# Step inputs and half of the state scan moved into the last key job, own steps dealt anew

## The diff under test

The step inputs are all done in the last window jobs (from the end of job 4 to the end of job 5), where before three of eight came among the `m` steps. The first half of the scan (parts 0 to 3) runs in window steps 44 to 47; the second half runs at `m` steps 5, 6, 9 and 10 (before: 8, 9, 10 and 12), and the carries at 12 and 13 (before: 13 and 14). Own steps of m0 to m2 are dealt 4, 5, 4, 3 instead of 0, 5, 5, 6 (in another alignment in m0). The sums are evicted three steps after their last step. Buffers are exchanged: `u_ring`, `m2_ring`, `k_cos`, `k_sin` and `k_rot` lie elsewhere, and both halves of the scan use one pair of temporaries. Waits follow the new places.

```diff
@@ lay_steps
             if m < 3:
-                first = 0 if m == 0 else 1
-                add_owns((2 * m + 6, 2 * m + 7), ((), (0, 1, 2, 3, 4), (5, 6, 7, 8, 9), (10, 11, 12, 13, 14, 15), ())[i + 1 - first])
+                add_owns((2 * m + 6, 2 * m + 7), ((0, 1, 2, 3), (4, 5, 6, 7, 8), (9, 10, 11, 12), (13, 14, 15))[i])
@@ tables
-WINDOW_AT = {window_at(n): j for j, n in enumerate((18, 19, 21, 23, 25, 27, 29, 30))}
-M3_AT = {window_at(n): j for j, n in enumerate((31, 32, 33, 34, 35, 36, 37, 38))}
-TURN_AT = {window_at(n): j for j, n in enumerate((20, 21, 23, 26, 27, 29, 30, 31))}
-STEP_IN_AT = {t: j for j, t in enumerate([window_at(n) for n in (43, 44, 45, 46, 47)] + [nth("m", 1), nth("m", 2), nth("m", 3) - 3])}
+WINDOW_AT = {window_at(n): j for j, n in enumerate((18, 19, 21, 23, 25, 27, 28, 29))}
+M3_AT = {window_at(n): j for j, n in enumerate((30, 31, 32, 33, 34, 35, 36, 37))}
+TURN_AT = {window_at(n): j for j, n in enumerate((21, 22, 23, 26, 27, 29, 30, 31))}
+STEP_IN_AT = {t: j for j, t in enumerate([window_at(39) + 3] + [window_at(n) for n in range(41, 48)])}
@@
-SCAN_AT = {nth("m", n): parts for n, parts in ((2, (0,)), (4, (1,)), (5, (2,)), (6, (3,)), (8, (4,)), (9, (5,)), (10, (6,)), (12, (7,)),
-                                               (13, (8, 9, 10, 11)), (14, (12, 13, 14, 15)))}
-CARRIES_AT = nth("m", 13)
-SUMS_AT = {after("m", 0): 0, after("m", 1) + 6: 1, after("m", 2) + 6: 2, V_STEPS[0]: 3}
+SCAN_AT = {**{window_at(44 + n): (n,) for n in range(4)},
+           **{nth("m", n): parts for n, parts in ((5, (4,)), (6, (5,)), (9, (6,)), (10, (7,)), (12, (8, 9, 10, 11)), (13, (12, 13, 14, 15)))}}
+CARRIES_AT = nth("m", 11)
+SUMS_AT = {after("m", m) + 3: m for m in range(3)} | {V_STEPS[0]: 3}
@@ load_step_inputs
-                    pool.wait_ge(u_stored, 16 * 16)
+                    pool.wait_ge(u_stored, 12 * 16)
...
+                if j == 4:
+                    pool.wait_ge(u_stored, 16 * 16)
@@ ScalarE take_sums, before the sums of m2
-                    act.wait_ge(half_scanned, 1)
-                    act.wait_ge(lags_stored, 16)
-                    act.wait_ge(k_own_ready, 1)
+                    act.wait_ge(half_scanned, 2)
+                    act.wait_ge(step_in_full, 8)
@@ TensorE, before window job 5
-                        pe.wait_ge(own_taken, own_order(2))
+                        pe.wait_ge(state_act, 4 * step_inputs_before(t))
@@ TensorE, first step of job 5: bank 3 last, and only it waits for own job 2
+                if job == 5 and i == 0:
+                    order = [(k, n) for k in range(2) for n in range(3)] + [(k, 3) for k in range(2)]
...
+                    if job == 5 and i == 0 and (k, n) == (0, 3):
+
+                        pe.wait_ge(own_taken, own_order(2))
@@ TensorE step_inputs
-                kind, job = sums_at(t)
-                if kind == "k":
-                    pe.wait_ge(u_taken, 4)
-                elif job == 0:
-                    pe.wait_ge(kz_ready, PAST)
-                else:
-                    pe.wait_ge(mt_lo_ready, 4 * job)
+                pe.wait_ge(u_taken, 4 if sums_at(t)[0] == "k" else 3)
```

More of the change, by code:

```diff
@@ L350, in build_program @@
             small[:, n, :] for n in range(16)]
-        k_cos = at("k_cos", S5 + 37376, [P, 2 * HEADS, HALF_QK])
-        k_sin = at("k_sin", S5 + 39424, [P, 2 * HEADS, HALF_QK])
-        k_rot = at("k_rot", S5 + 41472, [P, QK])
+        k_cos = at("k_cos", UR, [P, 2 * HEADS, HALF_QK])
+        k_sin = at("k_sin", UR + 2048, [P, 2 * HEADS, HALF_QK])
+        k_rot = at("k_rot", UR + 4096, [P, QK])
         state = at("state", S5, [P, CHUNKS, 2, 32])
-        u_own = at("u_own", S5 + 49152, [P, GROUPS + 1, OWN_CHUNKS])
+        u_own = at("u_own", S5 + 49664, [P, GROUPS + 1, OWN_CHUNKS])
         kz_lo = at("kz_lo", KZ, [P, PAST, QK], F32R)
@@ L361, in build_program @@
               for m, pair in enumerate(((X, X + 8192), (X + 32768, X + 40960), (S5 + 32768, S5 + 40960), (X + 16384, X + 49152)))]
-        u_ring = at("u_ring", UR, [P, 2, 8, CHUNKS])
-        m2_ring = at("m2_ring", UR + 8192, [P, 2, 8 * P])
+        u_ring = at("u_ring", UR + 8192, [P, 2, 8, CHUNKS])
+        m2_ring = at("m2_ring", S5 + 41472, [P, 2, 8 * P])
         k_own = at("k_own", RS + 2048, [P, QK])
         tree_t0, tree_t1 = at("tree_t0", S5 + 33280, [P, 32, 2, 16]), at("tree_t1", S5 + 37376, [P, 32, 2, 16])
-        half_t0, half_t1 = at("half_t0", UR, [P, 32, 2, 16]), at("half_t1", UR + 4096, [P, 32, 2, 16])
         carries = at("carries", UR, [P, 30, 2, 32])
@@ L969, in take_m2 @@
                     act.wait_ge(m2_stored, 16 * j)
-                else:
-                    act.wait_ge(k_rotated, 4)
-                    act.wait_ge(kz_ready, 4)
                 for stage, part in zip((m2_stage[:, 0:6 * P], m2_stage[:, 6 * P:8 * P]), turned_parts(bank, 0, P)):
@@ L1061, in keep_carries @@
                 act.wait_ge(half_scanned, 2)
+                act.wait_ge(k_own_ready, 1)
                 A.activation(carries[:, 0:14], state[:, 7:PAST_CHUNKS:8], ACT.Copy).then_inc(carries_kept, 1)
@@ L1318, in scan_part @@
                         if half == 0:
-                            dve.wait_ge(k_own_ready, 1)
                             dve.wait_ge(scan_factors_ready, 1)
+                            for stored in m3_stored:
+                                dve.wait_ge(stored, 4 * 16)
                         else:
+                            dve.wait_ge(half_scanned, 1)
                             dve.wait_ge(step_in_full, 8)
@@ L1324, in scan_part @@
                     level, first, pairs = ((0, 0, 32), (0, 64, 32), (1, 1, 32), (2, 3, 16))[part]
-                    carry(state, ((tree_t0, tree_t1), (half_t0, half_t1))[half], level, first, 1 << level, pairs,
+                    carry(state, (tree_t0, tree_t1), level, first, 1 << level, pairs,
                           slice(16 * half, 16 * half + 16), half_scanned if n % 4 == 3 else None)
@@ L1356, in take_k @@
                 if b == 6:
-                    for stored in m3_stored:
-                        dve.wait_ge(stored, 4 * 16)
-                    dve.wait_ge(m2_stored, 8 * 16)
+                    dve.wait_ge(u_stored, 16 * 16)
                 rotate(psum[:, bank, :].rearrange("p (g d) -> p g d", d=HALF_QK), k_cos, k_sin, k_rot[:, :], b, k_rotated)
```

## What the kernel has to compute

```python
CHUNK, S5_GROUP, S5_STATE = 64, 16, 64
h = rms_norm(x, norm_pre)
u_s, z_s, q, k, v, z_r, gl_s, gl_r = split(h @ w_in)          # x is 1024 x 2048, all float32
y_s = s5_mixer(u_s, ...) * silu(z_s)                          # a diagonal complex scan over the 1024 rows
y_r = retention(q, k, v) * silu(z_r)                          # chunkwise, 8 heads, decays
m   = sigmoid(gl_s) * (y_s @ w_proj_s5) + sigmoid(gl_r) * (y_r @ w_proj_ret)
out = x + rms_norm(m @ w_out, norm_post)

def s5_mixer(u, ...):                                         # u as 64 groups of 16
    bu = u @ B                                                # complex, 64 states per group
    xr, xi = associative_scan(x_t = a * x_{t-1} + bu_t)
    y = xr @ C_re - xi @ C_im + d * u
    g = gelu(y); return g * sigmoid(g @ w_glu + b_glu)
```

## Where the time went without the edit

| | before |
|---|---|
| median time, 3 runs | 766.0 us (764.71 to 822.73) |
| the profiled execution's own time | 759.64 us |
| its span (slowest core, core 2) | 757.8 us |
| spans of the 8 cores | 742.9 to 757.8 us |
| TensorE busy | 710.4 us (94%) |
| VectorE busy | 526.4 us (69%) |
| ScalarE busy | 414.3 us (55%) |
| DMA | 192.06 MB, mean 253 GB/s |

### Its profile

The page is one execution under the profiler, slowest core; times in us unless marked ns, Lnnn a source line. Parts: engine busy times, 40 slices in busy tenths (PEclk is TensorE's granted clock), DMA queues, the critical chain, the costliest instruction groups (busy, mean ns, idle before and its releaser), DMA issues.

```text
span 757.8 us, 9267 instructions; the slowest of 8 cores (742.9 to 757.8 us)
## 1 busy us (share of the span) xinstructions
PE 710.4 (94%) x3522; PEld 579.4 (76%) x3522; DVE 526.4 (69%) x562; ACT 414.3 (55%) x510; POOL 128.5 (17%) x236
## 2 busy tenths in 40 slices
PE   8999999999799899999979989979988999989995
PEld 5888877888688787888858868768766887777863
DVE  4542599595498786343687796896993255979976
ACT  4564753534133553497848845636563346757764
POOL 4888880000000000110100000000411000102100
PEclk9999999999999999999999999999999999999999
DMA  8689656579269989879895947749796869999993
GB/s 258 230 266 298 238 176 204 187 221 255 86 173 300 310 266 315 284 262 301 274 342 159 303 154 217 255 165 317 206 318 238 250 202 320 335 322 340 329 329 133
DMA packets 71373, 192.06 MB, mean 253 GB/s; under 512 B 23456, under 2 KB 23584, under 8 KB 71072
## 3 DMA queue, kind: packets, MB, share of 16 engines
q1 hardware_dynamic: 62144, 162.19, 67.9%
q0 software_dynamic: 6016, 21.40, 8.8%
q10 hardware_dynamic: 3168, 7.87, 2.6%
HBM read 174.13 MB, written 17.30 MB: 253 GB/s over the span
## 4 chain that ended last, share of the span: by engine, by line
PE 60%; DVE 17%; DMA 15%; ACT 4%; issue 3%; ACTq 0%; SPq 0%; DVEq 0%; POOL 0%; POOLq 0%
PE psum L1613 18%; PE psum L1615 17%; PE psum L1614 17%; DMA raw<-in_wstream 7%; DVE rests L1198 4%; DMA raw<-in_xrow 3%; DMA more_raw<-in_wstream 2%; PE psum L1823 2%; PE psum L1845 2%; ACT heads L921 2%; DMA raw<-in_xT 2%; DMA m_ring<-m3d 1%; DVE mt L1412 1%; DVE state L1184 1%; DVE state L1300 1%
## 5 line engine op out<-in xcount | busy, mean ns | idle before, releaser
L1198 DVE TENSOR_TENSOR rests<-raw,heads 128x1024 fp32r<-128x1024 f32 x224 | 268.3, 1222 | 167.8 <-ACT heads L921 166.1
L921 ACT ACTIVATE heads<-raw 128x1024 fp32r<-128x1024 f32 x224 | 233.4, 1051 | 209.1 <-PE psum L1615 104.5
L1613 PE MATMUL psum<-heads,x_hi 128*128 128x512 f32 x360 | 145.5, 404 | 14.3 <-DVE rests L1198 12.5
L1614 PE MATMUL psum<-heads,x_lo 128*128 128x512 f32 x360 | 142.4, 395 | 0.0
L1615 PE MATMUL psum<-rests,x_hi 128*128 128x512 f32 x360 | 142.1, 395 | 0.0
L1613 PE MATMUL psum<-x_hi,heads 128*128 128x512 f32 x256 | 102.2, 399 | 3.0 <-DVE rests L1198 1.9
L1615 PE MATMUL psum<-x_lo,heads 128*128 128x512 f32 x256 | 100.5, 392 | 0.0
L1614 PE MATMUL psum<-x_hi,rests 128*128 128x512 f32 x256 | 100.5, 392 | 0.0
L1613 PEld LDWEIGHTS psum<-heads,x_hi 128*128 128x128 f32 x360 | 68.7, 191 | 33.9 <-DVE rests L1198 16.0
L1615 PEld LDWEIGHTS psum<-rests,x_hi 128*128 128x128 f32 x360 | 68.8, 191 | 14.9
L1614 PEld LDWEIGHTS psum<-heads,x_lo 128*128 128x128 f32 x360 | 68.9, 191 | 13.3
(11 more groups left out here) (242 smaller groups left out, 1023.0 us busy)
## 6 DMA issues: line engine op xcount, KB each, us to landing
raw<-in_wstream SPq DMA_DIRECT2D x208, 512.0 KB, 6.9
more_raw<-in_wstream SPq DMA_DIRECT2D x32, 512.0 KB, 18.0
raw<-in_xrow SPq DMA_DIRECT2D x28, 512.0 KB, 6.1
raw<-in_xT SPq DMA_DIRECT2D x16, 512.0 KB, 5.9
turned<-u_stage SPq DMA_DIRECT2D x16, 256.0 KB, 5.9
m2d<-m_stage ACTq DMA_DIRECT2D x8, 512.0 KB, 3.0
m3d<-m_stage POOLq DMA_DIRECT2D x8, 512.0 KB, 9.1
u_ring<-turned POOLq DMA_DIRECT2D x8, 512.0 KB, 8.5
```

What stands on the lines that cost most here:

```text
L921: A.activation(heads[:, n % HEADS_RING, 0:tiles, :], src[:, 0:tiles, :], ACT.Copy).then_inc(head_ready, 1)
L1198: V.tensor_tensor(rests_of[raw_place(e)][:, 0:tiles, :], src[:, 0:tiles, :], hi[:, 0:tiles, :], ALU.subtract).then_inc(rest_ready, 1)
L1613: T.matmul(bank, a_hi, b_hi, start=first, stop=False)
L1614: T.matmul(bank, a_lo, b_hi, start=False, stop=False)
```

## Timing with the edit

Change in run time: -3.1%.

| | before | after |
|---|---|---|
| median time | 766.48 us | 741.81 us |
| the profiled execution's own time | 759.64 us | 741.15 us |
| its span (slowest core) | 757.8 us | 739.4 us |
| mean span of the 8 cores | 750.2 us | 732.5 us |
| TensorE busy | 710.4 us | 705.0 us |

The ratio of the times is 0.9689, with a 95% interval of 0.9640 to 0.9737: the kernel is 3.1% faster. The two profiled executions differ by 18.5 us and the medians by 24.7 us, since the profiled execution of before was shorter than its timed runs (764.7 us and more). What follows accounts for the 18 us of the traces; no trace shows where the other 6 us lie. Kernels are compared by the ratios of their timed executions, without those in which the cores of one die ran at a lower clock.

The account below looks back on a forecast made before the run. TensorE is busy 94% of the span, so only its idle time and the clock can give gains. 6 + 1.5 + 2.4 + 2.5, about 12 us, less 3 us gives -9 us: 757 us, range 747 to 768.

Parts of the forecast that it names:

- The sums: Stretches around 450, 490 and 550 us: moving scan parts and spreading own steps recovers about 6 of 11.3 us idle.
- 1.5 us of clock: In those same three stretches: a higher granted clock brings 1 to 2 us, entered as 1.5.
- the step inputs' wait of 2.4 us: Last step inputs no longer sit behind the last key blocks, so TensorE's 2.4 us wait goes.
- ran the ring dry: Every scan part, about 5 us of VectorE, that falls among own steps empties the ring of split tiles.
- the scan moved out: Four scan parts, some 20 us of VectorE, move into the last window steps, where VectorE is busy 7 of 20 us.
- the even deal: Own steps, about 1.2 us of VectorE per tile, are spread more evenly; part of the 6 us idle recovered.
- The outputs' first table: Carries scanned two steps earlier, so this table, loaded after the scan, needs no wait: up to 3.3 us, entered as 2.5.
- crowded transfers and new waits: Window steps get busier, transfers already at 0.92 of the DMA engines' time, new tile waits likely: 3 us taken off.
- The strong way to the other side: Step inputs' 1 MB loads crowd the k job's weight stream, scan delays key blocks; loss exceeds the sums' gain, about 770 us.

## Looking back

### Why the prediction was wrong

It forecast 757 us, 9 us less than before, with a range of 747 to 768; measured were 741.8 us, a ratio of 0.969. The direction was right. The main cause of the outcome is that three separate losses of TensorE went, of which the forecast sized one too low, left one out and expected one to go for a wrong reason. By the means over the cores, in the traces: the sums took 12.3 us less (beside the 5.3 us of step inputs that only moved), the window jobs 6.1 us less, the stretch from the sums to the outputs 5.8 us less, and the k job took back 6.8 us. That is 17.4 us; the medians differ by 24.7 us, and the other 6 to 7 us are in no trace, since the profiled execution of before was that much shorter than its timed ones. By the traces alone the change would have ended near 748 us, just inside the range, with two steps of the forecast still wrong.

- **Left out: the new places of the windows.** The forecast had no term for them. TensorE waits three times for a window that VectorE has just begun to build, 5.5 us on the profiled core, the second largest wait in the view of the whole span from which the forecast took the others; and the diff builds the last two windows a step ahead of their turns. The new places of windows, turns and output tables alone, put into the kernel before, shortened the window jobs from 182.2 to 175.1 us and gave a ratio of 0.987. The waits were 4.3 to 6.0 us per core; a lower clock behind one of them, on five of the eight cores, made it 6 to 7 us.
- **The sums: right mechanism, sized too low.** Predicted were 6 of 11.3 us idle in three stretches of 20 us, 1.5 us of clock, and the step inputs' wait of 2.4 us, together 9.9 us. The third of these stretches, a burst of carry scans at 550 us, lies already behind the sums. Measured: idle in the sums fell from 11.0 to 2.1 us, and the sums by 12.3 us, the rest of it by a higher clock (0.98 to 0.99 on the mean). The three stretches held 11.3 us of idle time, where the profiled core idled 19 us in all from the first sum to the last output matmul.
- **Not every scan part ran the ring dry.** The forecast said that each part that falls among own steps does. Before, TensorE waited for `rests` over 1 us only twice in the sums of core 3, each time behind two parts in adjacent steps. The rows show the first: two parts with one tile's rest between them hold VectorE for 11 us.

```profile
435.92 1.22 DVE L1295 TENSOR_TENSOR tree_t<-state,scan_re 128x1024 f32<-128x1024 f32 x1
...
440.83 1.23 DVE L1198 TENSOR_TENSOR rests<-raw,heads 128x1024 fp32r<-128x1024 f32 x1
441.97 1.22 DVE L1295 TENSOR_TENSOR tree_t<-state,scan_re 128x1024 f32<-128x1024 f32 x1
...
446.88 3.50 DVE L1198 TENSOR_TENSOR rests<-raw,heads 128x1024 fp32r<-128x1024 f32 x3
...
448.16 0.79 PE L1613 MATMUL psum<-heads,x_hi 128*128 128x512 f32 x1 [3.14 <-DVE rests L1198]
```

- **What did it in the sums was only in part what the forecast named.** It named the scan moved out and the even deal. In the changed kernel with the old deal alone the sums lost 3.4 us. With the whole scan back and the carries late they lost 2.1 us, and 4.1 us against the changed kernel with only the carries late. With deal and scan both old they lost 6.5 us. Another 7.5 us stay gone even then, and no run isolates them: that kernel differs from the kernel before with the new places in that the step inputs and their evictions have left the sums (ScalarE is busy 87.4 us there instead of 100.5), and in waits and buffers that came with it. Of these the 2.4 us wait for the key blocks is seen in the trace; the rest is argued, not shown. Half of them came back in the k job, 3.8 us longer.
- **The outputs' first table: the step failed.** The forecast took 2.5 us from loading the first table earlier. The wait that it read, 3.3 us, was never for that table. Before, on the profiled core, TensorE starts the output matmuls at 572.0 us and waits 3.3 us at 579.5 us for the second table; the load of this one stands in the queue behind a load that needs VectorE's copies of the scanned states. After, the first table is loaded at 526.9 instead of 554.0 us on core 1, but the second only behind those copies, at 547.7 us, and the wait remains: 2.1 us on the mean of the eight cores where it was 2.9. The carries were moved less than the forecast had it, too: kept two steps earlier, but scanned only one. What shortened this stretch by 5.8 us was the end of a wait for `rests` at its start (2.5 to 3.4 us on every core, behind the burst of carry scans) and the clock behind it, 0.95 to 0.97. That a gain came in this place is thus luck for the term of 2.5 us. Putting the carries back to their late place did not bring the wait for `rests` back, but cost this stretch 4.1 us through another, for the copied states (1.8 to 3.7 us on the eight cores).

```profile
579.47 0.43 PE L1928 MATMUL psum<-m,u_own 128*32 128x128 f32 x8 [3.31 <-DMA m_ring<-m3d]
```

- **The k job: a cost seen, sized too low.** Three microseconds were taken off for crowded transfers and new waits; measured were 6.8 us. About 3 us of it are the scan in the window steps: with the scan's first half back among the sums the k job was 2.8 to 3.6 us shorter, and a wait of 2.3 us for `rests` just ahead of the sums was gone on all eight cores. The other 4 us are the step inputs': of two kernels with deal and scan both old, the one with the early step inputs has a k job 3.8 us longer, beside the moved 5.3. They show at the first of them, ahead of the k job, where TensorE waits for ScalarE's evictions, 1.6 to 5.8 us, and behind that wait the clock falls on five cores: 0.83 over 20 us on the profiled one. There the crowding that was forecast is in the trace: the four loads of the first two step inputs are issued at 267 to 269 us, the DMA engines are busy 0.99 to 1.00 of the time from 270 to 300 us, and ScalarE, which makes heads and evictions in one order, waits for late weight tiles before it can evict (the same core):

```profile
280.10 1.95 PE L1841 MATMUL psum<-u_ring,m_ring 128*128 128x128 f32 x16
...
281.99 1.07 ACT L921 ACTIVATE heads<-raw 128x1024 fp32r<-128x1024 f32 x1 [3.31 <-DMA raw<-in_wstream]
285.38 1.06 ACT L921 ACTIVATE heads<-raw 128x1024 fp32r<-128x1024 f32 x1 [2.32 <-DMA raw<-in_wstream]
286.34 4.17 ACT L989 ACTIVATE state<-psum 64x512 f32<-64x512 f32 x4
...
290.57 0.79 PE L1610 MATMUL psum<-heads,x_hi 128*128 128x512 f32 x1 [5.78 <-ACT state L989]
```

On core 0, where the eviction starts at 282.02 us, right behind the step input's matmuls, the wait is 1.6 us. No run separates the late tiles from the rest of this cost.

- **What the forecast did not see: the chain behind the first step input.** Its load waits for the stores of the output tables. With these tables one step later, and nothing else changed, TensorE's wait for that load grew from at most 1.7 us to between 6 and 10, the k job from 104.4 to 112.0 us, and the ratio from 0.969 to 0.982. The move of the tables by one step, which looked like bookkeeping, is thus what made the early step inputs affordable: by the ratios the early step inputs with their buffers and waits, before deal and scan are changed, bring 0.005 (0.9871 to 0.9821, less than the intervals resolve), and the late tables cost 0.013.

The strong way to the other side that was named, a k job that loses more than the sums gain, is what came nearest with the old places of windows, turns and output tables: then the k job took 20 us more than before, 5.3 of them moved work, and most of the gain was lost (0.988).

### What to carry to other kernels

Match every wait in the bottleneck engine's list with every table or place that the diff touches before summing, above all the small shifts of one step: here they were worth as much as the change's headline. Ask of a wait which load or which instruction of a group it is for, by its time, before taking it for the one that the change moves. When a step is moved ahead, follow its input back through loads and stores to the last producer; the slack of that chain, which here was next to none, decides whether the move pays. A wait can cost more than its idle time, because the clock may fall behind it.

### What the runs showed of the hardware

A wait of 2.20 us could bring the granted clock down for the next microseconds, and did not do so each time. In the kernel before, all eight cores wait 2.20 us at the last but one turn of the windows. On cores 0 to 3 and 7 the clock over the 4 us behind it was 0.57 to 0.67 and the 16 matmuls took 2.95 to 3.90 us; on cores 4, 5 and 6 it was 1.00 and they took 2.23 us. Waits of 3.0 to 3.1 us for `rests`, at 443 to 451 us before, left the clock at 1.00 on cores 0, 5, 6 and 7 and brought it to 0.50 to 0.64 on cores 2, 3 and 4. What decides between the two, no run here isolates. The 16 matmuls of the first step input took 3.75 us behind a wait of 10.33 us where they took 2.02 behind one of 0.89 us. So the gain was larger than the idle time that went: the mean span fell by 17.7 us, the idle time of TensorE in it by 13.3 us (45.0 to 31.7).

Chips differ as well: the kernel before had a median of 768.7 us on the chip of the first four experiments and of 763.3 us on that of the last three. And the two stretches that no experiment touched, up to the first window job's result and behind the last output matmul, were together up to 4 us longer in some of the experiments' traces than in those of before and after, and differed by over 2 us between two traces of one chip. This is why ratios on one chip, and stretches, are compared here and not spans of single traces.
